# An encoder layer on eight cores: part of mixer B's keys and values moved beside the first norm, part of the output projection moved beside mixer B's attention

**Profiler page.** How to read it: one execution, slowest core, us unless ns; L and a number is a source line. 1 busy time by engine, 2 the same in 40 slices (tenths; PEclk the granted TensorE clock), 3 DMA queues, 4 the chain that set the end, 5 groups by cost and what they waited for, 6 DMA issues and landing times.

```text
span 3948.6 us, 67065 instructions; the slowest of 8 cores (3927.7 to 3948.6 us)
## 1 busy us (share of the span) xinstructions
PE 3517.5 (89%) x24728; PEld 1927.0 (49%) x24728; DVE 1750.6 (44%) x4644; ACT 1462.4 (37%) x1899; POOL 151.5 (4%) x280
## 2 busy tenths in 40 slices
PE   2689999899899999492999999999997999999998
PEld 1257777644466666341444444444443444444443
DVE  5833333445500000012068877777942444444445
ACT  3213333599799999403123333333330000000001
POOL 0000000000000000000000000000000000000000
PEclk7799999999999999795999999999998999999999
DMA  8321211377500000433546655666788667766763
GB/s 221 101 41 27 44 25 29 110 242 251 168 1 2 1 2 1 114 57 113 80 93 142 140 127 116 146 148 147 168 181 207 134 143 158 150 136 150 160 140 127
DMA packets 241131, 448.38 MB, mean 114 GB/s; under 512 B 143664, under 2 KB 160432, under 8 KB 229296
## 3 DMA queue, kind: packets, MB, share of 16 engines
q0 software_dynamic: 55104, 168.35, 25.5%
q1 hardware_dynamic: 185712, 275.76, 22.7%
HBM read 528.50 MB, written 83.89 MB: 155 GB/s over the span
## 4 chain that ended last, share of the span: by engine, by line
PE 79%; DVE 7%; DMA 6%; issue 4%; ACT 3%; SPq 0%; DVEq 0%; ACTq 0%; POOL 0%; POOLq 0%
PE psA L784 19%; PE psA L815 11%; PE psB L815 11%; PE psA L678 7%; PE psB L702 6%; PE psA L747 3%; PE psA L720 3%; PE psA L661 2%; PE psB L580 2%; PE psA L580 2%; PE psA L573 2%; DMA arena<-xT 2%; PE psB L573 2%; PE psB L769 2%; PE psB L625 2%
## 5 line engine op out<-in xcount | busy, mean ns | idle before, releaser
L784 PE MATMUL psA<-arena 128*128 128x512 bf16 x4096 | 935.3, 381 | 24.5 <-ACT arena L973 21.2
L784 PEld LDWEIGHTS psA<-arena 128*128 128x128 bf16 x4096 | 392.5, 99 | 448.3 <-issue 33.6
L923 ACT ACTIVATE arena<-psA 128x1024 bf16<-128x1024 f32 x512 | 497.1, 1021 | 40.6 <-PE psA L678 23.9
L815 PE MATMUL psA<-arena 128*128 128x512 bf16 x2048 | 452.4, 379 | 27.4 <-DVE arena L1324 25.9
L815 PE MATMUL psB<-arena 128*128 128x512 bf16 x2048 | 452.5, 379 | 0.0
L973 ACT ACTIVATE arena<-psA 128x512 bf16<-128x512 f32 x256 | 152.3, 596 | 528.7 <-PE psA L784 490.5
L995 ACT ACTIVATE arena<-arena 128x2048 bf16<-128x2048 f32 x8 | 15.3, 1910 | 896.7 <-DVE arena L1354 896.7
L702 PEld LDWEIGHTS psB<-arena 128*128 128x128 bf16 x4096 | 273.1, 98 | 130.4 <-issue 9.9
L815 PEld LDWEIGHTS psA<-arena 128*128 128x128 bf16 x2048 | 199.2, 98 | 272.8 <-issue 34.8
L678 PE MATMUL psA<-arena 128*128 128x512 bf16 x1024 | 305.0, 379 | 30.6 <-issue 6.6
L702 PE MATMUL psB<-arena 128*128 128x129 bf16 x4096 | 318.1, 220 | 4.4 <-DVE arena L1195 3.0
(11 more groups left out here) (179 smaller groups left out, 3871.6 us busy)
## 6 DMA issues: line engine op xcount, KB each, us to landing
arena<-xT SPq DMA_DIRECT2D x44, 2048.0 KB, 10.3
arena<-UT_l POOLq DMA_DIRECT2D x128, 512.0 KB, 7.2
arena<-V_l POOLq DMA_DIRECT2D x128, 512.0 KB, 19.5
act_d<-arena SPq DMA_DIRECT2D x128, 256.0 KB, 6.9
Gd<-arena SPq DMA_DIRECT2D x8, 4096.0 KB, 20.6
arena<-act_d SPq DMA_DIRECT2D x128, 256.0 KB, 4.0
arena<-Gd SPq DMA_DIRECT2D x128, 256.0 KB, 5.0
arena<-wA POOLq DMA_DIRECT2D x8, 1536.0 KB, 13.3
```

The source lines that it names most:

```text
L784: ins = e.matmul(bank(half), UT[c % NU][:, dk, :], h2T[:, dk, half * 512:(half + 1) * 512], start=(dk == 0), stop=(dk == 15))
L815: ins = e.matmul(bank(k % 8), AT[gsl][:, j, tt * 128:(tt + 1) * 128], Vc[gsl][j][:, oc * 512:(oc + 1) * 512], start=(j == 0), stop=(j == G ...
L923: e.activation(out=bE[n % 3], in_=psA[:, (n % 2) * 1024:(n % 2 + 1) * 1024], func=AF.Exp, scale=SCALE).then_inc(b_e, 1)
```

**Starting point.**

| | before |
|---|---|
| median of 3 runs | 3950.29 us (3946.93 to 4309.3) |
| profiled execution, its own time | 3950.41 us |
| span of the profiled core (7) | 3948.6 us |
| spans of the eight cores | 3927.7 to 3948.6 us |
| TensorE matmul busy | 3517.5 us (89%) |
| VectorE / ScalarE busy | 1750.6 (44%) / 1462.4 us (37%) |
| moved by DMA | 448.38 MB, mean 114 GB/s |

**Task.**

```python
def reference(x, ...):
    h = rms_norm(x, norm1_g)
    qa, ka, va, qb, kb, vb = jnp.split(h @ w_in, splits, axis=-1)
    # mixer A: 8 heads of 128, dilated windows (at most 1024 tokens to either side), ALiBi
    out_a = dilated_window_attention(qa_, ka_, va_)
    # mixer B: 8 query heads, 2 key/value heads, all 8192 tokens
    qb_ = apply_rope(rms_norm(to_heads(qb, 8), q_norm_g), cos, sin)
    kb_ = apply_rope(rms_norm(to_heads(kb, 2), k_norm_g), cos, sin)
    out_b = gqa_block_attention(qb_, kb_, to_heads(vb, 2))
    x = x + concatenate([out_a, out_b], axis=-1) @ w_out          # 2048 -> 2048
    x = x + peer_ffn(rms_norm(x, norm2_g), ...)   # queries x @ w_query, top 16 of product keys,
                                                  # 16384 experts, gelu, gates
    return rms_norm(x, final_norm_g)
```

**Patch.** Four things are done.

- The window's keys and values for mixer B are computed while the window is normed, from the normed chunk in `hwin`, two chunks behind the norm, and are stored to `K_scr` and `V_scr` in DRAM. The later key stage goes through 20 chunks instead of 32; the six units of window keys are loaded from DRAM and normed and turned between the other ten. The norm's squares come in four quarters instead of two halves, and one more weight block (`Wkw`) is loaded at the start.
- Head 0 of mixer A is projected in pieces between the tiles of mixer B's queries.
- The half of the output projection that reads mixer A's result is spread over mixer B's attention, one matmul in most steps, through one PSUM bank, and VectorE adds each group to `acc`, which is loaded with x when the attention begins. The other half follows tile by tile, with the second norm of a tile beside the next tiles. `w_out` and `w_query` are laid out in contiguous pieces, and loaded ahead.
- The 8 gate blocks of a tile stand at half-chunks 20, 22, 23, 24, 26, 27, 28 and 29 of its 30, instead of 20 to 27.

```diff
+    wq = din("wq", [4, 128, 16 * 512])
     subkT_d = din("subkT", [128, 16, 128])
     UT_l = din("UT_l", [128, 128, 16 * 128])
...
+    V_scr = nc.dram_tensor("V_scr", [128, 12, 520], BF16, kind="Internal").ap()
     Gd = nc.dram_tensor("Gd", [8, 128, 128, 128], BF16, kind="Internal").ap()
     x1_scr = nc.dram_tensor("x1_scr", [128, 8 * D], F32, kind="Internal").ap()
...
+    Wob = [ar.alloc([128, 8, 512], BF16) for _ in range(2)] + Woa
...
+    def first_half_at(n):
+        h, i = n // 64, n % 64 - 12
+        cnt, span, base = (40, 50, 40 * h) if h < 4 else (24, 36, 160 + 24 * (h - 4))
+        if not 0 <= i < span:
+            return range(0)
+        return range(base + cnt * i // span, base + cnt * (i + 1) // span)
+
+    def first_half_groups(h):
+        return range(5 * h, 5 * h + 5) if h < 4 else range(20 + 3 * (h - 4), 23 + 3 * (h - 4))
...
+    Wq = [ar.alloc([128, 16, 512], BF16), mixB.rearrange("p a b -> p (a b)").rearrange("p (a b) -> p a b", a=16)]
...
+    GOFF = (20, 22, 23, 24, 26, 27, 28, 29)
+
     def gate_at(hc):
-        tt, g = hc // TILE, hc % TILE - 20
-        return 8 * tt + g if tt < 8 and 0 <= g < 8 else None
+        tt, r = hc // TILE, hc % TILE
+        return 8 * tt + GOFF.index(r) if tt < 8 and r in GOFF else None
...
     def a_pieces_at(step):
+
         n = len(A_PIECES)
-        return A_PIECES[(n * step + 39) // 40:(n * (step + 1) + 39) // 40]
+        if step < 0:
+            return A_PIECES[7 * (step + 8):7 * (step + 9)]
+        lo, span = (8, 32) if step < 40 else (0, 40)
+        i = step % 40 - lo
+        return A_PIECES[(n * i + span - 1) // span:(n * (i + 1) + span - 1) // span] if i >= 0 else []
...
-    NKV = 2 * (S // 512)
+
+
+    NKV = (S - WIN) // 256
+    WSLOT = (0, 1, 3, 5, 7, 8)
+    KEY_UNITS = [u for m in range(10) for u in ((WSLOT.index(m), 6 + m) if m in WSLOT else (6 + m,))]
...
+            def window_kv_out(ck):
+                e.wait_ge(y_ev, 4 * (ck + 1))
+                e.dma_start(out=K_scr[:, ck, :], in_=k_st[ck % 2].rearrange("p a b -> p (a b)")).then_inc(y_o[ck % 2], 16)
+                e.dma_start(out=V_scr[:, ck, :], in_=v_st[ck % 2].rearrange("p a b -> p (a b)")).then_inc(y_o[ck % 2], 16)
...
-            e.wait_ge(n_h, NCK)
-            e.dma_start(out=ropeQ, in_=ropeT[:, 8:16, :]).then_inc(q_rp, 16)
+                if ck >= 5:
+                    window_kv_out(ck - 5)
+            for ck in range(NCK - 5, NCK):
+                if ck == NCK - 2:
+                    e.wait_ge(n_h, NCK)
+                    e.dma_start(out=ropeQ, in_=ropeT[:, 8:16, :]).then_inc(q_rp, 16)
+                window_kv_out(ck)
...
             e.dma_start(out=Wst.rearrange("p a b -> p (a b)"), in_=wkvB).then_inc(k_ws, 16)
...
+            nu = 0
+
+            def key_unit():
+                p, C = nu, KEY_UNITS[nu]
+                if C < 6:
+                    if C >= 2:
+                        e.wait_ge(k_obd, KEY_UNITS.index(C - 2) + 1)
+                    e.dma_start(out=k_w[C % 2], in_=K_scr[:, 2 * C:2 * C + 2, :].rearrange("p a b -> p (a b)")).then_inc(k_wl[C % 2], 16)
+                if p:
+                    e.wait_ge(k_obd, p)
+                e.dma_start(out=rope4, in_=ropeT[:, 4 * C:4 * C + 4, :]).then_inc(k_rp, 16)
+                return nu + 1
+
+            for t in range(NKV):
+                if t >= 2:
+                    e.wait_ge(k_xbd, t - 1)
+                e.dma_start(out=k_xst[t % 2].rearrange("p a b -> p (a b)"), in_=xT[NCK + t]).then_inc(k_x[t % 2], 16)
+                if t == 1:
+                    e.dma_start(out=V_B[:, 0:24, :].rearrange("p a b -> p (a b)"),
+                                in_=V_scr.rearrange("p a b -> p (a b)")).then_inc(k_vl, 16)
                     e.wait_ge(a_fin, 16)
-                if ck % 2 == 0 and ck >= 2:
-                    C = ck // 2 - 1
-                    if C:
-                        e.wait_ge(k_obd, C)
-                    e.dma_start(out=rope4, in_=ropeT[:, 4 * C:4 * C + 4, :]).then_inc(k_rp, 16)
-            e.wait_ge(k_obd, 15)
-            e.dma_start(out=rope4, in_=ropeT[:, 60:64, :]).then_inc(k_rp, 16)
+                    nu = key_unit()
+                if t >= 2 and t % 2 == 0:
+                    nu = key_unit()
+                if t >= 3 and t % 2 == 1 and (t - 1) // 2 in WSLOT:
+                    nu = key_unit()
+            while nu < 16:
+                nu = key_unit()
+            e.wait_ge(k_kt, 32)
+            e.wait_ge(k_ev, 4 * NKV)
+            e.dma_start(out=acc, in_=x_own.rearrange("(tt p) d -> p tt d", p=128)).then_inc(o_x, 16)
             e.wait_ge(b_fin, 16)
-            e.dma_start(out=acc, in_=x_own.rearrange("(tt p) d -> p tt d", p=128)).then_inc(o_x, 16)
-            e.wait_ge(o_add, 32)
             e.dma_start(out=g2_b, in_=g2_d).then_inc(h_g, 16)
-            e.dma_start(out=x1_scr, in_=acc.rearrange("p a b -> p (a b)")).then_inc(h_x1, 16)
+            for tt in range(8):
+                e.wait_ge(o_add, 32 + 4 * (tt + 1))
+                e.dma_start(out=x1_scr[:, tt * D:(tt + 1) * D], in_=acc[:, tt, :]).then_inc(h_x1, 16)
 
...
+            e.dma_start(out=Wkw.rearrange("p a b -> p (a b)"), in_=wkvB).then_inc(y_w, 16)
             e.dma_start(out=WqB[0].rearrange("p a b -> p (a b)"), in_=wqB[0]).then_inc(q_w, 16)
             e.dma_start(out=WqB[1].rearrange("p a b -> p (a b)"), in_=wqB[1]).then_inc(q_w1, 16)
...
-            e.wait_ge(b_fin, 16)
+            e.wait_ge(k_kt, 32)
+            e.wait_ge(k_ev, 4 * NKV)
             for oc in range(4):
                 if oc >= 2:
                     e.wait_ge(o_mm, 8 * (oc - 1))
-                e.dma_start(out=Wo[oc % 2], in_=w_out3[:, :, oc * 512:(oc + 1) * 512]).then_inc(o_w[oc % 2], 16)
-            e.wait_ge(h_tc, 32)
-            e.wait_ge(h_x1, 16)
-            e.dma_start(out=subkT, in_=subkT_d).then_inc(w_k, 16)
+                e.dma_start(out=Woa[oc % 2].rearrange("p a b -> p (a b)"), in_=w_out[0, oc]).then_inc(o_w[oc % 2], 16)
+            for oc in range(4):
+                if oc < 2:
+                    e.wait_ge(b_pv, 256)
+                else:
+                    e.wait_ge(o_mm, 8 * (oc + 1))
+                e.dma_start(out=Wob[oc].rearrange("p a b -> p (a b)"), in_=w_out[1, oc]).then_inc(o_v[oc], 16)
+            e.wait_ge(b_fin, 16)
             for piece in range(4):
-                if piece >= 2:
+                if piece == 1:
+                    e.wait_ge(o_mm, 64)
+                elif piece >= 2:
                     e.wait_ge(w_mm, 8 * (piece - 1))
-                e.dma_start(out=Wq[piece % 2], in_=wq3[:, :, piece * 512:(piece + 1) * 512]).then_inc(w_w[piece % 2], 16)
+                e.dma_start(out=Wq[piece % 2].rearrange("p a b -> p (a b)"), in_=wq[piece]).then_inc(w_w[piece % 2], 16)
+                if piece == 0:
+                    e.dma_start(out=subkT, in_=subkT_d).then_inc(w_k, 16)
...
-            for ck in range(NCK):
-                if ck >= 2:
+            for ck in range(NCK + 2):
+                if ck >= 2 and ck < NCK:
                     e.wait_ge(n_rtd, ck - 1)
-                for half in range(2):
-                    e.wait_ge(n_sqd, 2 * ck + half + 1)
-                    for dk in range(8):
-                        ins = e.matmul(bank(ck % 2)[:, 0:256], ones_bf, n_sq[half][:, dk, :], start=(half == 0 and dk == 0),
-                                       stop=(half == 1 and dk == 7))
+                for qr in range(4 if ck < NCK else 0):
+                    e.wait_ge(n_sqd, 4 * ck + qr + 1)
+                    for dk in range(4):
+                        ins = e.matmul(bank(ck % 2)[:, 0:256], ones_bf, n_sq[qr % 2][:, dk, :], start=(qr == 0 and dk == 0),
+                                       stop=(qr == 3 and dk == 3))
                     ins.then_inc(n_ss, 1)
 
-
-            def queries_turned(tt):
-                e.wait_ge(q_krd, tt + 1)
-                if tt:
-                    e.wait_ge(q_tc, 2 * tt)
-                for hh in range(8):
-                    ins = e.transpose(bank_bf(6)[:, hh * 128:(hh + 1) * 128], q_kr[tt % 2][:, hh * 128:(hh + 1) * 128], ident_bf)
-                ins.then_inc(q_tp, 1)
-
-            e.wait_ge(n_h, NCK)
-            e.wait_ge(q_w, 16)
-            e.wait_ge(q_w1, 16)
-            e.wait_ge(c_id, 16)
-            for tt in range(8):
-                for half in range(2):
-                    if tt >= 2:
-                        e.wait_ge(q_cp, 2 * (tt - 2) + half + 1)
-                    for dk in range(16):
-                        ins = e.matmul(bank(2 + 2 * (tt % 2) + half), hwin[:, dk, 1024 + tt * 128:1024 + (tt + 1) * 128],
-                                       WqB[half][:, dk, :], start=(dk == 0), stop=(dk == 15))
-                    ins.then_inc(q_ps, 1)
-                if tt >= 2:
-                    queries_turned(tt - 2)
-            queries_turned(6)
-            queries_turned(7)
+                w = ck - 2
+                if w >= 0:
+                    if w == 0:
```

(232 more changed lines are left out.)

291 lines of the change are left out of this document (153 added, 138 removed).

**Effect.** Faster: a run takes 4.1% less time than it did.

The changed kernel takes 3777.16 us (median of 4 runs, 3773.1 to 3817.3), against 3949.4 us before: a ratio of 0.9589, with a 95% interval of 0.9508 to 0.9669. So 172 us were gained where 272 were forecast.

The account below looks back on a forecast made before the run. The bound differs by stage (VectorE in the norm, TensorE in merged queries, ScalarE's exps in attention B), so terms were summed by stage: 40 - 25 - 103 + 25 - 181 - 28 = -272, giving 3678 us, between 3630 and 3735.

Parts of the forecast that it names:

- what happens between mixer B's attention and the experts: Attention's end to expert queries' end: 369 us before, then 57 projection, 113.5 queries, about 17 other; 181 us less, largest term.
- The key stage: Mixer B's keys: twelve fewer chunks save 118 us, 15 given back for VectorE's 16 units; 103 us less.
- the other danger that it named: Key stage, within the strongest way to no gain: keys become bound by VectorE, only 30 us saved; no separate chance.
- Queries merged with head 0: Queries (90 us) and head 0 (56 us) merge into a stretch bound by TensorE's 65.6 + 55.5 us: 25 us less.
- Gates: Expert gate stretch: 16 matmuls take 4.8 us against 3.5 plus about 0.9; about 3.5 us a tile, 28 less.
- The norm: Norm stage: 4 MB weight load, about 5 MB stores, roughly 26 us; two trailing chunks of matmuls; about 40 us more.
- Attention B: Mixer B's attention with 256 added matmuls: steps 8 us longer, about 17 us stall for x; 25 us more.

**Why the forecast of 3678 us was 99 us too low.**

**The outcome.** The kernel became 172 us faster, and the largest part is what happens between mixer B's attention and the experts. From the last exp to the first expert matmul it took 371.4 us before and 187.9 after. There the load of `w_out` had 41.4 us of the chain to itself and that of `wq` 20.1, half of the projection's 113.5 us moved beside the attention, and the norm of a tile went beside the projection of the next. The forecast had 181 us for this, and 183.5 were measured. With the moved half run behind the attention instead, this stretch was 59.3 us longer and the attention 21.7 shorter, so 59.3 of the 183.5 us are shown to be its. The other 124 us, the loads taken out of the chain and the norm beside the projection, are read from the two chains; no run put them back one by one.

**The key stage, where the forecast lost most.** It reckoned that twelve of 32 chunks taken out save 118 us, and gave 15 back because VectorE's 160 us of work on the 16 key units had to fit into 197. The first number was right: with the six added window units left out (zeros in place of their keys) the stage took 200.2 us, 115.6 less than before (110.6 by the medians of the eight cores). The second was the step that failed: the six units cost 68 us, not 15. The forecast asked only whether VectorE has the time for them, and it has: it is busy 158 of 268 us, so the other danger that it named, a stage bound by VectorE, did not come about either. What it left out is a wait. The six units cost so much because the rotary table has one buffer. A unit holds it for 7.6 us of VectorE's time, then the next table has to land, and SyncE's queue, which waits for the buffer, also holds the loads of x; its waits for the table grew from 144.5 to 200.2 us, 15 times each, while no engine was busy for more than 71% of the stage. With a second table buffer, and for its room the load of the window's values moved to the end of the stage, the stage took 226.3 instead of 268.2 us and the kernel 3743.63; with the table's loads moved to another queue and still one buffer it took 265.3 and the kernel 3777.14. So the buffer is the cause shown for 42 of the 68 us, and the queue only the place where it could be seen first. What is left, 26 us over the stage without the units, is to be set against the 15 that were given; what holds these 26 was not taken apart. The Trainium skill, "Trainium Kernel Development and Optimization", section "Best Practices", asks for double-buffering to overlap DMA with compute; x had two buffers here, the table did not, and the runs agree with 42 us.

**Queries merged with head 0.** The forecast added the TensorE times of both (65.6 + 55.5 us) and called the sum the new length, 25 us less. That is what a stage bound by TensorE takes; this one was not. The merged stretch became 7.7 us shorter (139.5 to 131.8), and mixer A's attention behind it 15.7 us longer (486.6 to 502.3), so together they grew by 8.0 us, 33 more than forecast: 17 in the merged stretch and 16 behind it. With head 0 put back behind the queries, and the pieces of head 1 spread from the attention's first step again, the two took 139.1 and 487.1 us, 626.1 together as before the change. In the merged stretch TensorE waited 6.0 and 5.3 us for VectorE to empty a bank, as those evictions stand behind the query work in VectorE's program, and another 7.3 us at its end for the last queries. Behind it, the projection had been hiding two loads, of the mask and of head 1's weights, that now make TensorE wait 4.1 and 6.5 us in the attention's first steps. The remaining 5 us of the attention's loss were not traced to a wait; TensorE was busy 4.2 us longer there, at a granted clock of 0.99 instead of 1.00.

**Gates.** The forecast took 4.8 us for a half-chunk with gates against 4.4 without waits, and gave 3.5 us a tile for spacing them. The traces show a tile every 117.4 us before and 115.6 after: 1.8 us a tile, 14.2 us in the stage instead of 28. Most of the 4.8 us is work: without a wait such a half-chunk takes 4.45, and the wait of about 1.6 us before a tile's first gate stays in both. So the term that was mis-sized is the waiting that spacing removes.

**The norm, near for partly wrong reasons.** The stage became 37.4 us longer (forecast 40). In the traces that is three parts. VectorE's first instruction started at 51.7 us instead of 40.9, as it waits for small constants that land beside one more block of weights: 10.8 us. Then VectorE took 14.5 us more from its first instruction to its last: in the steady part a chunk takes 10.2 us instead of 8.5, since VectorE now waits 1.8 us for ScalarE's root in each (the row below), and ScalarE in turn waits for TensorE's sums of squares, which stand behind 7 us of window matmuls. And two chunks of window matmuls trail the last norm: 12.1 us. The forecast had the last part and extra DMA traffic, for which it took 26 us; 4 MB and 5 MB at the 195 GB/s that it read come to 46, and VectorE's wait in each chunk was not in it. So that the sum landed within 3 us is luck in part.

```profile
153.12 1.75 DVE L1184 RECIPROCAL arena<-arena 128x256 f32<-128x256 f32 x1 [1.83 <-ACT arena L969]
```

**What was right.** The stretch between the attention and the experts came within 3 us. Attention B became 21.3 us longer (forecast 25), and for the reasons given: one stall of 11.2 us for x in the first head (forecast 17), and slightly longer steps, 10.1 us in all (forecast 8).

```profile
1125.76 0.59 PE L825 MATMUL psB<-arena 128*128 128x512 bf16 x1 [11.18 <-DVE arena L1396]
```

That is TensorE in the changed kernel, the second group of the projection waiting for VectorE's first addition, which waited for x.

**What to carry to other kernels.**

When work is packed into fewer rounds, add up for each buffer how long one use holds it and how long its refill takes, not only how busy the engines are. The single-buffered table, loaded once in each pair of chunks, left the pairs at 17.1 to 20.3 us; with six more units it was the bound here, though its 256 KB are a small part of the traffic. The sign stood in the trace of before: SyncE's queue already waited 9 us for that buffer, 14 times.

Moving a wait to another queue shows whether the queue or the resource holds the loop; here the kernel's time stayed the same (3777.14 us against 3777.16) and only the name of the waiter changed. And before two stages are merged, look at which loads the second one was hiding, and read the merged stretch and the one behind it apart: here the first won 7.7 us and the second lost 15.7.

**What the runs showed of the hardware that was not expected.**

A small load that is issued early can still land very late. In the changed kernel the 64 KB table `iota`, issued right behind the first chunk of x, took 47.7 us to land, against 36.3 before, beside the first chunks of x and three weight blocks of 2 MB each instead of two:

```profile
arena<-iota SPq DMA_DIRECT2D x1, 64.0 KB, 47.7
```

The first chunk of x itself had landed by 10.4 us, so VectorE's wait of 50.3 us was for the constants.

TensorE's granted clock in the key stage was 0.82 with one table buffer, 0.89 with two and 0.93 before the change. Its 1412 matmuls there kept TensorE busy 190.3 us with one buffer and 179.1 with two. But with one buffer and the table's loads on the other queue the same matmuls took 179.1 us as well, at a mean clock of 0.83. So the mean granted clock of a stretch does not by itself say how long its matmuls keep TensorE busy.

In the norm stage the granted clock rose from 0.60 to 0.95, with the window's matmuls in TensorE's gaps (busy 42.7 of 104 us before, 109.8 of 124 after). In stretches of 20 us of the changed kernel it was 0.51 and 0.50 from 20 to 60 us, while TensorE stood still or nearly so, 0.71 in the next, and 1.00, the upper of its two levels, from 80 us on.
